# Second norm's sums spread by a tile of ones, bias tables loaded into other memory ahead of the prompt's compression, three score products of the samples in one bank

## The edit

Three parts.

1. The second norm: products of a 128x128 tile of ones with the summed squares (258 columns, two halves, twice) give the sums on every partition at once. ScalarE takes the root of each half straight from PSUM, with 1/D as scale and a column with EPS as bias, and VectorE the reciprocal; the diagonals and the spread are gone for this norm. VectorE scales three tiles before it makes the first weight's low part, not after. The cached layer takes w1's second half first, which is now loaded in the middle of the first feed-forward.
2. The prompt's bias tables (bp, bpc, bmask, bnew) move to the memory in which the merge gates sgA and sgB lay, and these move to where the tables were. The tables' loads are issued after the first store of keys and values and wait no more for the prompt's compression; bsel and bwin still do.
3. The samples' window product and the two products with the selected keys go into three 32-row parts of one PSUM bank, one after the other, in place of three banks at three places of the plan.

```diff
+W1_UNIT = 25
...
-        bp = place(o_bias, "bp", [P, GQ, 512])
-        bpc = place(o_bias, "bpc", [P, GQ, NCP])
-        bmask = place(o_bias, "bmask", [P, 512 + NCP])
         bsel = place(o_bias, "bsel", [NH * SQ, PAST])
-        bnew = place(o_bias, "bnew", [NH * SQ, SQ])
+        sgB = place(o_bias, "sgB", [NR, 1024])
+        sgA = place(o_bias, "sgA", [NR, 1024])
...
-        sgB = place(o_set, "sgB", [NR, 1024])
-        sgA = place(o_set, "sgA", [NR, 1024])
+        bp = place(o_set, "bp", [P, GQ, 512])
+        bpc = place(o_set, "bpc", [P, GQ, NCP])
+        bmask = place(o_set, "bmask", [P, 512 + NCP])
+        bnew = place(o_set, "bnew", [NH * SQ, SQ])
...
# SyncE
+                elif u == W1_UNIT:
+                    e.dma_start(w1[:, 1, :, :], d["w1"][:, 1]).then_inc(w1_second_in, 16)
...
-            e.dma_start(w1[:, 1, :, :], d["w1"][:, 1]).then_inc(comp_in, 16)
...
# GpSimd
-            for j in range(2):
-                kv_store(j)
-            e.wait_ge(prep_ready, 1)
+            kv_store(0)
             e.wait_ge(bias_out, 16)
...
+            e.dma_start(bnew[:, :], bass.AP(tensor=fd, offset=PAST, ap=[[LF, NH], [1, SQ], [1, SQ]])
+                        ).then_inc(table_in, 16)
+            kv_store(1)
+            e.wait_ge(prep_ready, 1)
             e.dma_start(bsel[:, :], bass.AP(tensor=fd, offset=0, ap=[[LF, NH], [1, SQ], [1, PAST]])
                         ).then_inc(table_in, 16)
...
# ScalarE, second norm
+                    e.wait_ge(eps_ready, 1)
+                    for a in range(2):
+                        e.wait_ge(ssum_ready, 2 + a)
+                        e.activation(rinv[:, HT * a:HT * a + HT], out2(RINV_SLOT[1])[:, a, :], ACT.Sqrt, scale=1.0 / D,
+                                     bias=root5[:, 5:6]).then_inc(root_ready, 1)
...
# VectorE, second norm
+                    for a in range(2):
+                        e.wait_ge(root_ready, 2 + a)
+                        ins = e.reciprocal(rinv[:, HT * a:HT * a + HT], rinv[:, HT * a:HT * a + HT])
+                    chain(ins)
+                for k in range(KD if n == 0 else 3):
+                    scaled(k)
                 if n:
                     late_lo(0)
-                for k in range(KD if n == 0 else 3):
-                    scaled(k)
...
# VectorE, the samples' scores of the selected keys
-                    c0 = 512 * (kind == "sD")
-                    e.tensor_tensor(ss[:, c0:c0 + 512], o, bsel[:, c0:c0 + 512], ALU.add).then_inc(emptied[bank], 1)
-                    e.wait_ge(emptied[bank], use + 1)
+                    x = 1 + (kind == "sD")
+                    c0 = 512 * (x - 1)
+                    ins = e.tensor_tensor(ss[:, c0:c0 + 512], PS[R * x:R * x + R, USE["sB",][0], :], bsel[:, c0:c0 + 512],
+                                          ALU.add)
...
# TensorE
+            def second_sums():
+                o = out2(RINV_SLOT[1])
+                e.wait_ge(ssq_ready, 13)
+                e.wait_ge(h_ready, KD)
+                for a in range(2):
+                    mm(o[:, a, :], ones[:, :], ssq[:, HT * a:HT * a + HT], start=True, stop=False)
+                e.wait_ge(sq_last, 2)
+                for a in range(2):
+                    mm(o[:, a, :], ones[:, :], rinv[:, HT * a:HT * a + HT], start=False, stop=True
+                       ).then_inc(ssum_ready, 1)
...
             ada_sum(G_NORM)
-            norm_sum(1)
+            second_sums()
             ada_turn(G_NORM)
-            norm_spread(1)
...
-                e.wait_ge(ms_ready, 2)
-                for c in range(2):
+                e.wait_ge(w1_second_in, 16 + 16)
+                for c in (1, 0):
...
                     e.wait_ge(sel_in, 16 * 2 * NPG)
-                    mm(o, q_all, kc[:, t0:t0 + 4, :].rearrange("p t k -> p (t k)"), start=True, stop=True
-                       ).then_inc(filled[bank], 1)
+                    for x, keys in enumerate((kw[:, :, :], kc[:, 0:4, :], kc[:, 4:8, :])):
+                        ins = mm(PS[R * x:R * x + R, bank, :], q_all, keys.rearrange("p t k -> p (t k)"), start=True,
+                                 stop=True)
+                    ins.then_inc(filled[bank], 1)
```

More of the change, by code:

```diff
@@ L219 @@
 BANK = {}
-_turn = {"gates": 2, "queries": 3, "conv_turn": 2, "conv": 3, "sA": 2, "sB": 3, "sC": 2,
-         "sD": 3, "sE": 2, "sG": 3, "sH": 2, "sI": 3, "norm2": 2}
+_turn = {"gates": 2, "queries": 3, "conv_turn": 2, "conv": 3, "sA": 2, "sB": 3,
+         "sE": 2, "sG": 3, "sH": 2, "sI": 3, "norm2": 2}
 def _bank(entry):
@@ L354, in build @@
         w1_end = o_mix[0]
-        bp = place(o_bias, "bp", [P, GQ, 512])
-        bpc = place(o_bias, "bpc", [P, GQ, NCP])
-        bmask = place(o_bias, "bmask", [P, 512 + NCP])
+        bsel_start = o_bias[0]
         bsel = place(o_bias, "bsel", [NH * SQ, PAST])
-        bnew = place(o_bias, "bnew", [NH * SQ, SQ])
+        sgB = place(o_bias, "sgB", [NR, 1024])
+        sgA = place(o_bias, "sgA", [NR, 1024])
+        stok = place(o_bias, "stok", [NO, 2, 256])
         assert o_bias[0] <= w1_end
@@ L459, in build @@
         raw_h_lo = at("raw_h_lo", o_ch, [P, 2, 1024], F32R)
-        raw_b = at("raw_b", bias_start, [P, 4, 1024])
-        raw_b_lo = at("raw_b_lo", bias_start, [P, 4, 1024], F32R)
+        raw_b = at("raw_b", table_start, [P, 3, 1024])
+        raw_b_lo = at("raw_b_lo", table_start, [P, 3, 1024], F32R)
+        raw_s = at("raw_s", bsel_start, [P, 1, 1024])
+        raw_s_lo = at("raw_s_lo", bsel_start, [P, 1, 1024], F32R)
+        assert 2 * KF * NO * 4 <= table_start and table_start + 3 * 4096 <= 3 * SET
         acc_of = [at("acc_n", o_norm[0], [P, NMOD, 4 * 256]), at("acc_s", o_S, [P, NMOD, 4 * 256])]
@@ L480, in build @@
         ADA_BANK = (7, 6, 7, 6, 7, 5)
-        SUM_BANK = (0, 4)
+        SUM_BANK = 0
         RINV_SLOT = (1, 1)
@@ L633, in build @@
         psum_free, silu_ready, hid_hi, hid_lo = sem("psum_free"), sem("silu_ready"), sem("hid_hi"), sem("hid_lo")
-        w1_first_in = bias_in
+        w1_first_in, w1_second_in = bias_in, vec_in
+        eps_ready = sem("eps_ready")
         land_in = [sem(f"land_in{i}") for i in range(8)] + ada_first_in + x_in + [cond_in]
@@ L761, in _ @@
             e.memset(ones[:, :], 1.0)
+            e.memset(root5[:, 5:6], EPS).then_inc(eps_ready, 1)
             def sum_squares(n):
@@ L850, in _ @@
             e.memset(qs[:, :, :], 0.0).then_inc(zeroed, 1)
-            e.wait_ge(diag_ready, 4)
+            e.wait_ge(root_ready, 3)
             e.dma_start(root5[:, :], d["convT"].rearrange("p k t -> p (k t)")).then_inc(conv_in, 16)
@@ L931, in norm @@
                     e.activation(rinv[:, :], h[:, KD - 1, :], ACT.Square).then_inc(sq_last, 1)
-                e.wait_ge(ms_ready, n + 1)
-                e.activation(root5[:, 0:5], root5[:, 0:5], ACT.Sqrt).then_inc(root_ready, 1)
+                if n == 0:
+                    e.wait_ge(ms_ready, 1)
+                    e.activation(root5[:, 0:5], root5[:, 0:5], ACT.Sqrt).then_inc(root_ready, 1)
+                else:
+                    e.wait_ge(eps_ready, 1)
[3 more added lines that the diff above has]
+                                     bias=root5[:, 5:6]).then_inc(root_ready, 1)
                 if n == 0:
@@ L1315, in late_lo, with inv_root @@
                                 ).then_inc(l_lo, 1)
-            def inv_root(n):
-                e.wait_ge(ssum_ready, n + 1)
-                e.tensor_scalar(root5[:, 0:5], PS[:, SUM_BANK[n], 0:5], 1.0 / D, EPS, ALU.mult, ALU.add
+            def inv_root():
+                e.wait_ge(ssum_ready, 1)
+                e.tensor_scalar(root5[:, 0:5], PS[:, SUM_BANK, 0:5], 1.0 / D, EPS, ALU.mult, ALU.add
                                 ).then_inc(ms_ready, 1)
-                e.wait_ge(root_ready, n + 1)
+                e.wait_ge(root_ready, 1)
                 e.reciprocal(root5[:, 0:5], root5[:, 0:5]).then_inc(rinv_ready, 1)
-                e.wait_ge(rinv_ready, n + 1)
+                e.wait_ge(rinv_ready, 1)
                 e.tensor_tensor(rinv[:, 0:3 * P].rearrange("p (t q) -> p t q", t=3),
@@ L1331, in norm @@
             def norm(n):
-                spread = out2(RINV_SLOT[n])
+                spread = halves(rinv[:, :]) if n else out2(RINV_SLOT[n])
                 def scaled(k):
-                    if k == 0:
-                        e.wait_ge(spread_ready, 2 * n + 1)
+                    if n:
+                        e.tensor_tensor(halves(normed(n, k)), halves(h[:, k, :]), spread, ALU.mult).then_inc(nt_ready, 1)
+                    elif k == 0:
+                        e.wait_ge(spread_ready, 1)
                         e.tensor_tensor(normed(n, k)[:, 0:HT], h[:, k, 0:HT], spread[:, 0, :], ALU.mult)
-                        e.wait_ge(spread_ready, 2 * n + 2)
+                        e.wait_ge(spread_ready, 2)
                         e.tensor_tensor(normed(n, k)[:, HT:T], h[:, k, HT:T], spread[:, 1, :], ALU.mult
@@ L1700, in sample @@
                 elif kind == "sB":
```

(42 more changed lines are left out.)

16 lines of the change are left out of this document (5 added, 11 removed).

## The program it belongs to

```python
def rms_norm(x, g):
    y = xf * lax.rsqrt(jnp.mean(xf * xf, axis=-1, keepdims=True) + EPS)
    return (y * g)

# layer
h = x + 0.5 * mod[0, 2] * swiglu(modulate(rms_norm(x)), w_ffn1_gu, w_ffn1_down)
u = modulate(rms_norm(h))                    # the second norm
q, kc, ks, kw, gn, ch, cb, cc, mg = split_projection(u, w_in)
kv_c = compress_kv(rows, pe, w1, w2)         # cached rows and the prompt's
# every branch: logits + pos_bias(qpos, kpos, rel_bias), softmax, values
o = g0 * o_cmp + g1 * o_sel + g2 * o_win     # three branches
h = h + mod[1, 2] * ((sig(gA) * (o @ w_nsa_out) + sig(gB) * (conv @ w_conv_out)) @ w_out)
h = h + 0.5 * mod[2, 2] * swiglu(modulate(rms_norm(h)), w_ffn2_gu, w_ffn2_down)
y = rms_norm(h)
```

## Where the time went without the edit

| | |
|---|---|
| median of 3 runs | 703.83 us |
| profiled execution, its own time | 705.03 us |
| its span on the slowest core (core 0) | 703.1 us |
| spans of the 8 cores | 694.1 to 703.1 us |
| mean granted TensorE clock, core 0 | 0.986 |
| busy: TensorE / VectorE / ScalarE / GpSimd | 95% / 77% / 51% / 13% |
| HBM traffic over the span | 208 GB/s |
| chain of waits: TensorE / VectorE / DMA | 77% / 9% / 7% |

### One profiled run, no edit

One profiled execution on the slowest core, in us unless ns is written; L12 is line 12 of the kernel. 1 busy time (PEld: TensorE's weight loads), 2 busy tenths in 40 slices (PEclk: granted clock), 3 DMA queues, 4 the chain that ended last, 5 costly groups with the idle time before them and its releaser, 6 DMA issues.

```text
span 703.1 us, 12435 instructions; the slowest of 8 cores (694.1 to 703.1 us)
## 1 busy us (share of the span) xinstructions
PE 667.0 (95%) x4889; PEld 550.8 (78%) x4889; DVE 540.1 (77%) x873; ACT 357.8 (51%) x591; POOL 91.8 (13%) x106
## 2 busy tenths in 40 slices
PE   3879999999999999999999999999898899999996
PEld 0359988888899999999999998998445666666654
DVE  1457987777788999858878788654898679899985
ACT  1146555444455666722112214542667866777772
POOL 4234000000000000002312221663032000000000
PEclk9989999999999999999999998999999999999999
DMA  8974277777623323286776525558987579999990
GB/s 231 335 249 120 73 257 251 257 242 248 215 79 122 134 77 120 70 261 214 222 232 225 179 98 175 162 137 204 284 262 207 179 227 330 340 306 339 328 311 19
DMA packets 39106, 146.29 MB, mean 208 GB/s; under 512 B 5375, under 2 KB 6015, under 8 KB 35448
## 3 DMA queue, kind: packets, MB, share of 16 engines
q1 hardware_dynamic: 36592, 140.07, 61.1%
q0 software_dynamic: 1936, 4.89, 3.1%
q10 hardware_dynamic: 520, 0.53, 0.3%
HBM read 144.93 MB, written 1.07 MB: 208 GB/s over the span
## 4 chain that ended last, share of the span: by engine, by line
PE 77%; DVE 9%; DMA 7%; issue 2%; ACT 2%; SPq 2%; DVEq 0%; ACTq 0%
PE PS L2001 28%; PE PS L1952 16%; PE PS L2246 6%; PE PS L2248 6%; PE PS L2247 6%; PE PS L2102 5%; DMA raw<-in_w_gu 5%; PE PS L1901 2%; PE PS L1968 2%; DVE acc_s L1279 2%; DMA raw<-in_w_dn 1%; PE PS L2136 1%; DMA raw<-in_w_late 1%; DVE raw_lo L1314 1%; SPq L675 1%
## 5 line engine op out<-in xcount | busy, mean ns | idle before, releaser
L2001 PE MATMUL PS<-X,wh 128*128 128x258 f32 x1120 | 204.5, 284 | 0.2 <-DVE wl L1385 0.2
L2001 PEld LDWEIGHTS PS<-X,wh 128*128 128x128 f32 x1120 | 173.2, 189 | 13.0 <-issue 7.9
L2001 PE MATMUL PS<-X,wl 128*128 128x258 f32 x560 | 158.2, 283 | 0.0
L2001 PEld LDWEIGHTS PS<-X,wl 128*128 128x128 f32 x560 | 105.7, 189 | 0.0
L906 ACT ACTIVATE wh<-raw 128x640 fp32r<-128x640 f32 (+2 forms) x34 | 27.7, 815 | 112.8 <-PE PS L1952 88.6
L1952 PE MATMUL PS<-hl,wh 128*128 128x258 f32 x352 | 71.1, 283 | 0.0
L1385 DVE TENSOR_TENSOR wl<-S,wh 128x512 fp32r<-128x512 f32 x80 | 55.0, 687 | 15.3 <-ACT wh L976 14.7
L976 ACT ACTIVATE wh<-S 128x512 fp32r<-128x512 f32 x80 | 50.3, 629 | 30.0 <-DVE S L1403 17.4
L1296 DVE TENSOR_TENSOR wl<-raw,wh 128x768 fp32r<-128x768 f32 (+2 forms) x35 | 32.8, 938 | 29.4 <-ACT wh L906 29.3
L1952 PEld LDWEIGHTS PS<-hl,wh 128*128 128x128 f32 x352 | 54.6, 190 | 0.0
L1952 PE MATMUL PS<-X,wh 128*128 128x258 f32 x272 | 52.7, 284 | 0.3 <-DVE wl L1296 0.3
(11 more groups left out here) (560 smaller groups left out, 1458.8 us busy)
## 6 DMA issues: line engine op xcount, KB each, us to landing
ada<-in_w_ada SPq DMA_DIRECT2D x24, 1024.0 KB, 7.6
raw<-in_w_gu SPq DMA_DIRECT2D x44, 512.0 KB, 5.1
raw_l<-in_w_late SPq DMA_DIRECT2D x32, 512.0 KB, 9.3
raw<-in_w_late SPq DMA_DIRECT2D x31, 512.0 KB, 7.0
ada_l<-in_w_ada SPq DMA_DIRECT2D x24, 512.0 KB, 4.8
raw_e<-in_w_late SPq DMA_DIRECT2D x16, 512.0 KB, 11.3
raw_h<-in_w_late SPq DMA_DIRECT2D x14, 512.0 KB, 10.4
raw_b<-in_w_late SPq DMA_DIRECT2D x14, 512.0 KB, 12.0
```

The costliest lines, as they stand in the source:

```text
L2001: ins = mm(triple(i, PASS_BANK[j]), w[:, k, :], X[:, s, which, k, :], start=(j in (A11, A12, S1) and k == 0 and w is wh_ and which == 0), ...
```

## A guess before measuring

The prediction took TensorE to bound the kernel where the change acts first. From 703.8 us it subtracted 5 us for the norm and 1 us for the tables, giving 697.8, stated as 698.0 us, range 694.5 to 701.8.

## Timing with the edit

The kernel needs nearly the same time, 0.3% more.

The kernel after the change takes 706.14 us (the median); the kernel before, run on the same chip, 704.09 us. The ratio is 1.003 with a 95% interval of 1.0017 to 1.0043: slower by 0.3%. On another chip it was 708.61 us against 705.0 us, ratio 1.0054 (1.0038 to 1.007). The forecast was 698 us. Executions in which a die ran at a lower clock are left out of all ratios, and of the times that the experiments give.

What follows compares the result with a forecast made beforehand.

Steps and rivals of the forecast that it cites:

- the joined products: Samples' three products (1.04 us each) joined: counted under 1 us, because VectorE, busy 45 of 50 us there, keeps its work.
- the clock and the start of the cached layer: Second norm on TensorE: four wide products hold the clock at full; the cached layer starts near 430.3 instead of 433.53.
- its length: Cached layer on TensorE: with the clock held, its 64 records take 5.3 us, not 9.3.
- their modulation starts about 2.6 us earlier (square root after its table load, two reciprocals): VectorE and ScalarE after the second norm: last low part ends near 442.5, not 445.2; next weight's low part follows at 443.8.
- I count 5 us there: Gain counted from the second norm to the first key/value unit, which TensorE alone could end at 443.5 instead of 450.6.
- the start carries over: Key/value units after the modulation: they fill TensorE without gaps, so their earlier start is kept.
- the weight may land sooner: Weight that took 7.46 us to land: bias tables no longer share the DMA engines with the weights; counted 1 us.
- The way to the other side: Second weight half late, units stalled, clock halved again, VectorE absorbing the rest, longer sums adding 1 us: 704.8 us; slower 0.05.
- the units stall on the modulation: Link in the slower case, 704.8 us: key/value units on TensorE wait for VectorE's and ScalarE's modulation.

## Review

### Why the prediction was wrong

The main cause of the measured outcome: the new norm lets VectorE begin to scale later, and GpSimd, which comes in the same chain, issues its gathers and every load behind them 3 to 4.5 us later; these loads are still in flight when TensorE needs weight units 15 to 19, whose landings they delay. (Units are the 512 KB weights of the stream behind the first feed-forward, counted from 0; one is ready when VectorE has made its low part. Times "after the first feed-forward" are counted from its last product, as medians of the 8 cores.)

That the norm costs the time was seen from both sides. With the old norm put back and all else new, the time was that of the kernel before (ratio 0.9981, 0.9946 to 1.0016). With the new norm kept and the tables' old places and order put back, the kernel stayed slower than the kernel before by 0.6% (ratio 1.006, 1.004 to 1.0081); the joined products, which it kept too, left every weight unit where it was when they were taken apart again. That the loss runs through GpSimd's loads was seen by moving six of the gathers into GpSimd's idle time ahead of the modulation and changing nothing else: unit 14 was ready at the same time, and unit 19 3.8 us earlier (73.4 instead of 77.2 us after the first feed-forward). That kernel took 702.0 us, where on the same chip the kernel before with the new norm alone took 706.8 us; the changed kernel did not run on that chip.

What counts is how far GpSimd's loads are ahead of the weights. In the kernel before, the load of kw was issued 23.6 us ahead of unit 14's low part, and unit 19 came 7.8 us after unit 14; in the changed kernel these were 18.5 and 10.9 us, and with six gathers early 29.6 and 7.1 us.

**Right: the clock and the start of the cached layer. Too short: its length.** Forecast was that four wide products in place of narrow ones, a wait and a spread keep the clock at 1.00 and start the cached layer 3.2 us earlier. It started 3.5 us earlier (3.2 instead of 6.7 us after the first feed-forward), with a granted clock of 1.00 (2.4 GHz) where the kernel before had 0.50 (1.2 GHz) after its wait. It then took 7.3 us, not the 5.3 us of the sum. The sum had read the 12 records that touch a window of 1 us as 12 a microsecond; at full clock the records start 0.11 us apart in either kernel's trace, 9 a microsecond, so 64 of them take 7.1 us or a little more. The key/value units started 4 us earlier, where the sum had about 7. That miss cost nothing, since these units waited for the modulation anyway.

**Wrong, and the step that failed: "their modulation starts about 2.6 us earlier (square root after its table load, two reciprocals)".** The modulation ended 3.25 us later (21.4 instead of 18.1 us after the first feed-forward). Two terms were mis-sized.

- The reciprocals. The prediction names them without a price, and a start 2.6 us earlier leaves the two of them some tenths of a microsecond at most. They took 1.77 and 1.71 us, 3.4 us together. The trace of the kernel before had the price: its reciprocal over 5 columns took 0.19 us and the one over 68 columns 0.58 us, which is 6.2 ns a column, and an estimate of 1.75 us for 258 columns follows. With the reciprocals left out, scaling began 3.0 us earlier, the key/value units ended 2.9 us earlier, and the ratio to the kernel before was 0.9973 (0.9938 to 1.0008), measured on another chip than the change's 1.003 (1.0017 to 1.0043).
- GpSimd's share. In the kernel before VectorE scaled with the inverse roots in PSUM; now it reads both inputs from SBUF. GpSimd's first operation on four columns took 2.2 us instead of 0.35, on all 8 cores, while VectorE ran such operations back to back beside it, and ScalarE waited 1.58 us for it. The prediction had no term for this. The operation was as slow with the reciprocals left out, and took 0.34 us in the kernel with the old norm and everything else new. No kernel kept the new norm with its inverse roots in PSUM, so that the two SBUF inputs are the reason is not shown by a run. The Trainium skill, SBUF — State Buffer, section "Who interferes with whom", states that "A DVE instruction with two SBUF inputs contends with a GpSimd instruction that reads SBUF". The trace agrees with it: 2.2 us against 0.35 us.

**Wrong: "I count 5 us there", and "the start carries over".** These are the steps by which the prediction turned the norm's gain into 5 us and carried it through to the end. TensorE began the key/value units 4 us earlier and ended them 0.4 us earlier (56.6 instead of 57.0 us after the first feed-forward). The first unit waited for low parts of the modulation tile by tile, and the second for its weight's low part, which VectorE makes after the modulation: it was ready at 22.8 us, before at 19.5. A lead of TensorE over an engine that it needs next is no gain.

**Wrong in direction: "the weight may land sooner".** It was the term of 1 us for the tables; the weight on the chain took 8.85 us instead of 7.46, and between units 14 and 19 a lead of 0.6 us turned into a lag of 2.5 us. The prediction looked at what the tables wait for, the prompt's compression, and had no term for what GpSimd does before them. With the gathers late, dropping that wait moved the first table by 1.0 us; with the old norm and everything else new it moved it by 5.3 us (45.7 instead of 51.0 us after the first feed-forward). The new order also put bnew and a store ahead of bsel and bwin, which then landed 10 us later than before. That this order is not the main cause was shown by putting the tables' places and order back: 708.0 us against 708.6 us for the changed kernel on one chip, where the kernel before took 705.0 us.

**Right: the joined products** give under 1 us, because VectorE keeps its work (busy 44.9 of 50 us there, before 45.0). TensorE's time for them fell from 3.1 to 1.05 us, and with three banks again every unit had the same lag.

**The way to the other side** that the prediction named, a kernel slower by 1 us at 704.8 us, had its direction right and not its path: the second weight half and a halved clock played no part in the norm. One link of it, "the units stall on the modulation", did happen; GpSimd's loads, which made the loss, were not in it.

**What stays open.** Putting the norm alone into the kernel before gave 706.8 us, but on a chip where the kernel before could not be compared. The new norm alone and the other two parts alone each showed unit 19 about 1.3 us late in one profiled execution, so by the traces the tables' new order may carry up to half of the lag. The times show no share of it, and the traced execution of the kernel with the old norm took 4.3 us more than that kernel's median, so its trace may overstate the share. The granted clock between 500 and 550 us was 0.93 instead of 0.97; the lag hardly grew there (2.5 us at unit 19, 2.8 us at unit 40), but whether the lower clock adds to the loss was not tested. How the late loads slow the weights (by their bytes, their many small pieces, or their turn in the DMA engines) was not taken apart.

### What to carry to other kernels

When a change shortens one engine's part of a chain that several engines share, price each instruction that it puts on the others by the nearest row of the same operation, not of the same size: here a reciprocal over 258 columns took 1.7 us, and a multiply over 258 columns 0.42 us in the kernel before. Follow also the engine that issues DMAs in program order: a small operation that comes late on it makes all its later loads late, and the cost shows up far away, where these loads meet others. And look for idle time of that engine ahead of the wait: six gathers moved there, in the changed kernel, took 3.7 us off the way to the last instruction.

### What the runs showed of the hardware

- Three float32 products with 32 output rows each, put into three 32-row parts of one PSUM bank, ran side by side: 1.05 us for all three, where each alone took 1.05 us.
- GpSimd's issuing of DMAs stopped behind the tables in every trace, for 4 to 15 us (median of the 8 cores 5.9 us in the kernel before and 8.0 us after), whatever stood there: its next issue came 0.3 to 0.5 us after the landing of bnew, a load of 512 bytes in pieces of 16 (63.5 and 63.9 us after the first feed-forward in the kernel before, 64.0 and 64.3 us in the kernel after, 53.7 and 54.0 us with six gathers ahead of the modulation). That it waited for this load is inferred from the times. Where bnew was the last table, as in the kernel before, the stop hit nothing of weight; ahead of bsel and bwin it held both up.
- On one chip the kernel before had a mean granted clock of 0.95 on all cores and took 715 us, beside two kernels with the new norm at 0.99; where the change was timed it had 0.99 and took 704.09 us. Why, the runs don't tell.
